# A transformer layer with 32 experts on one core: new orders in the samples' attention and the output projection, and another end of the experts' loop

**Profiler page.** How to read it: one execution, slowest core, us unless ns; L and a number is a source line. 1 busy time by engine, 2 the same in 40 slices (tenths; PEclk the granted TensorE clock), 3 DMA queues, 4 the chain that set the end, 5 groups by cost and what they waited for, 6 DMA issues and landing times. The chain is left out here.

```text
span 1481.6 us, 21870 instructions
## 1 busy us (share of the span) xinstructions
PE 1385.4 (94%) x8444; PEld 655.7 (44%) x8444; DVE 634.1 (43%) x1575; ACT 321.1 (22%) x597; POOL 85.7 (6%) x126
## 2 busy tenths in 40 slices
PE   4999999988899899999999999999999999999997
PEld 2457777777776443333333333333333333333332
DVE  1274344477773645534323423342333233323334
ACT  3013222265550231111111111111111111111110
POOL 1201000222202100000000000000000000000001
PEclk9999899999999969999999999999999999999998
DMA  9876843544516659999999999999999999999994
GB/s 334 287 269 240 320 134 96 167 144 143 188 70 223 253 215 427 428 427 428 428 427 428 428 428 428 428 428 427 428 427 428 428 427 429 427 428 427 429 428 198
DMA packets 65475, 501.73 MB, mean 339 GB/s; under 512 B 6432, under 2 KB 12500, under 8 KB 40583
## 3 DMA queue, kind: packets, MB, share of 16 engines
q1 hardware_dynamic: 55056, 463.07, 75.7%
q0 software_dynamic: 10368, 37.97, 7.6%
HBM read 495.45 MB, written 9.15 MB: 341 GB/s over the span
## 5 line engine op out<-in xcount | busy, mean ns | idle before, releaser
L1191 PE MATMUL bank_v<-arena 128*64 128x512 f32 (+13 forms) x4916 | 820.5, 467 | 48.9 <-DMA arena<-in_w_gu 27.1
L1191 PEld LDWEIGHTS bank_v<-arena 128*64 128x64 f32 (+7 forms) x4916 | 333.2, 137 | 496.9 <-issue 349.1
L1191 PE MATMUL bank_s<-arena 128*64 128x512 f32 (+2 forms) x2004 | 426.6, 507 | 9.0 <-ACT arena L1088 6.6
L1191 PEld LDWEIGHTS bank_s<-arena 128*64 128x64 f32 (+2 forms) x2004 | 181.4, 143 | 222.4 <-issue 167.9
L969 DVE TENSOR_SCALAR arena<-bank_v 128x512 f32<-128x512 f32 x32 | 22.1, 692 | 376.1 <-PE bank_v L1191 376.1
L991 DVE TENSOR_TENSOR arena<-bank_v,arena 128x512 f32<-128x512 f32 x128 | 82.5, 686 | 122.7 <-PE bank_v L1191 122.7
L1085 ACT ACTIVATE arena<-arena 128x512 f32<-128x512 f32 x32 | 20.2, 630 | 395.4 <-DVE arena L969 395.4
L1195 PE MATMUL bank_s<-const_tables,arena 128*128 128x128 f32 (+3 forms) x605 | 93.8, 286 | 5.6 <-issue 3.0
L1195 PEld LDWEIGHTS bank_s<-const_tables,arena 128*128 128x128 f32 (+3 forms) x605 | 71.6, 170 | 55.5 <-issue 37.1
L996 DVE TENSOR_TENSOR x_rows<-x_rows,arena 128x512 f32<-128x512 f32 x128 | 82.8, 688 | 2.2
L1693 DVE TENSOR_TENSOR arena<-bank_v,arena 128x288 f32<-128x288 f32 (+10 forms) x128 | 49.5, 387 | 79.9 <-PE bank_v L1191 52.5
(11 more groups left out here) (122 smaller groups left out, 623.3 us busy)
## 6 DMA issues: line engine op xcount, KB each, us to landing
arena<-in_w_gu SPq DMA_DIRECT2D x128, 2048.0 KB, 24.0
arena<-in_w_dn SPq DMA_DIRECT2D x64, 2048.0 KB, 21.9
arena<-in_w_ada SPq DMA_DIRECT2D x12, 2048.0 KB, 11.6
arena<-in_w_in SPq DMA_DIRECT2D x10, 2048.0 KB, 12.5
arena<-in_state_win_kv POOLq DMA_DIRECT2D x8, 512.0 KB, 7.3
arena<-in_w_out SPq DMA_DIRECT2D x2, 2048.0 KB, 19.9
out_win_sample<-in_state_win_kv POOLq DMA_DIRECT2D x1, 4064.0 KB, 27.8
x_rows<-in_x_prompt POOLq DMA_DIRECT2D x4, 512.0 KB, 8.7
```

Source lines behind the costliest of these rows:

```text
L1191: return pe.matmul(out, l, r, start=first, stop=last)
```

**Old kernel.**

| | before |
|---|---|
| median of 3 runs | 1483.3 us (1476.0 to 1484.73) |
| the profiled execution | 1483.44 us, span 1481.6 us, granted clock 0.98 |
| PE busy | 1385.4 us (94%) |
| DVE, ACT, POOL busy | 634.1, 321.1, 85.7 us |
| DMA | 501.73 MB, mean 339 GB/s |

**Reference program.**

```python
def _nsa(q, q_rope, br_gates, rows, q_pos, o_win, p):      # rows: 1,024 cached rows a sample, by page table
    kc = _rmsnorm(_compress(rows[:, :, 0], p['cmp_pe_k'], p['cmp_w_k']), p['k_norm_g'][0])
    vc = _compress(rows[:, :, 1], p['cmp_pe_v'], p['cmp_w_v'])
    o_cmp, p_cmp = _cmp_attention(q, kc, vc, q_pos)
    idx, valid = _select_blocks(p_cmp, q_pos, nsb)
    ...                                                     # o_sel: attention over the selected blocks of 64
    return g[..., 0:1] * o_cmp + g[..., 1:2] * o_sel + g[..., 2:3] * o_win

def _expert(xb, e, w_gu, b_gu, w_dn, b_dn):
    gu = xb @ w_gu[e] + b_gu[e]
    g = jnp.minimum(gu[..., :D_EXPERT], 7.0)
    u = jnp.clip(gu[..., D_EXPERT:], -7.0, 7.0)
    return (g * jax.nn.sigmoid(SWIGLU_ALPHA * g) * (u + 1.0)) @ w_dn[e] + b_dn[e]

# layer: _mixer_out = (sigmoid(ga) * ym + sigmoid(gb) * ya) @ w_out
x = x + gt1 * _mixer_out(h_m, mo, o_nsa, ga, gb, p)
x = x + gt2 * _moe(_rmsnorm(x, g_ffn) * (1.0 + sc2) + sh2)
```

**Patch.** In the samples' attention, the cached rows are turned in other groups (five of eight in the step ahead of `recent_out` in rounds 1 to 3), each group waits for its own rows only, the window's exponential moves behind the copy of the compressed probabilities, and the selected scores' exponentials move from `recent` to `recent_out` in rounds 0 to 2. In the output projection the first half of all three tiles comes first, and the last product is the second half of tile 1. In the loop the one-hot matrix is turned between the two halves of the down projection. At the end no barrier stands; the result's rows are multiplied with the gate once, ahead of the one-hot products, and the products are added to the rows straight from PSUM.

```diff
+        gate2y = gate2[:, 1, 0:512]
@@ pe_late
-            for half in range(2):
-                for i in (2, 0):
-                    out_half(i, half)
+            for i in ORDER:
+                out_half(i, 0)
+            out_half(2, 1)
+            out_half(0, 1)
...
-            out_half(1, 0)
+            out_half(1, 1)
             turn_rows(1, 0)
             turn_rows(1, 1)
-            out_half(1, 1)
@@ pe_block
                 for c in range(2):
+                    if c == 1:
+                        pe.wait_ge(sem("gated_ready"), e + 1)
+                        for i, (o, n) in enumerate(TILES):
+                            last = tr(ebank(6)[:, o:o + n], goh[0:n, i, :])
+                        last.then_inc(sem("spread_turning"), 1)
...
-                pe.wait_ge(sem("gated_ready"), e + 1)
-                for i, (o, n) in enumerate(TILES):
-                    last = tr(ebank(6)[:, o:o + n], goh[0:n, i, :])
-                last.then_inc(sem("spread_turning"), 1)
@@ pe_late, behind the loop
-            blocks(pe, pe_block)
+            done = blocks(pe, pe_block)
+            pe.wait_ge(sem("spread_turned"), done + 1)
+            pe.wait_ge(sem("sum_drained"), 3 * done + 1)
+            pe.sem_inc(sem("sum_seen"), 1)
+            pe.wait_ge(sem("y_gated"), 1)
+            for i in range(2):
+                o, n = TILES[i]
+                for half in range(2):
+                    hp = slice(half * CAP, (half + 1) * CAP)
+                    mm(ebank(2 * i + half)[0:n, :], GT[hp, o:o + n], ub[hp, :], True, True).then_inc(sem("tail_filled"), 1)
+            pe.wait_ge(sem("y_drained"), done + 1)
+            pe.sem_inc(sem("sum_seen"), 1)
+            combine(5, 2).then_inc(sem("tail_filled"), 1)
             barrier(pe, "pe")
-            for i in range(3):
-                combine(2 * i, i).then_inc(sem("tail_filled"), 1)
-            barrier(pe, "pe")
+
+        def turned_groups(r, part):
+            if r == 0:
+                return ([(0, 1), (1, 1), (0, 0), (1, 0)], [(2, 0), (2, 1)], [(3, 0), (3, 1)])[part]
+            return ([(0, 1), (1, 1), (2, 1), (0, 0), (1, 0)], [(2, 0)], [(3, 0), (3, 1)])[part]
@@ rounds, front
-                between(done)
-                turn(r, 1)
+                if r == 0:
+                    between(done)
+                    turn(r, 1)
+                else:
+                    turn(r, 1)
+                    between(done)
+                turn(r, 2)
                 between(done)
@@ ve_late
             bias_part(1)
+            bias_part(2)
+            residual(1, 0)
             residual(2, 1)
-            bias_part(2)
...
             rows2(1)
-            residual(1, 0)
             residual(1, 1)
...
-            blocks(ve, ve_block, 5)
-            barrier(ve, "ve")
-            for i, (o, n) in enumerate(TILES[0:2]):
-                ve.wait_ge(sem("tail_filled"), i + 1)
-                for half in range(2):
-                    hs = slice(half * 512, half * 512 + 512)
-                    tt(fin[0:n, i, hs], ebank(2 * i + half)[0:n, :], gate2[0:n, 0, hs], mul, "y_gated")
-            tt(fin[:, 1, 512:], fin[:, 1, 512:], x[:, 1, 512:], add, "y_rows_late")
-            ve.wait_ge(sem("tail_filled"), 3)
-            tt(fin[:, 2, 0:256], ebank(4)[:, 0:256], gate2q, mul)
+            done = blocks(ve, ve_block, 5)
+            ve.wait_ge(sem("y_drained"), done + 1)
+            ve.tensor_tensor(ub, yb[:, :], gate2y, mul).then_inc(sem("y_gated"), 1)
+            for i, half in ((0, 1), (1, 0), (1, 1)):
+                hs = slice(half * 512, half * 512 + 512)
+                ve.wait_ge(sem("tail_filled"), 2 * i + half + 1)
+                tt(fin[:, i, hs], ebank(2 * i + half)[:, :], x[:, i, hs], add, "y_rows")
+            ve.wait_ge(sem("tail_filled"), 5)
+            tt(fin[:, 2, 0:256], ebank(5)[:, 0:256], gate2q, mul)
@@ se_late (tile 0, half 0, goes through ACT to POOL for its addition)
+                se.wait_ge(sem("spread_turning"), e + 1)
+                se.activation(GT[:, :], ebank(6)[:, 0:NTOK], ACT.Copy).then_inc(sem("spread_turned"), 1)
                 se.wait_ge(sem("dn_filled"), 2 * e + 2)
                 se.activation(yb[:, :], ebank(4)[:, :], ACT.Copy).then_inc(sem("y_drained"), 1)
-                se.wait_ge(sem("spread_turning"), e + 1)
-                se.activation(GT[:, :], ebank(6)[:, 0:NTOK], ACT.Copy).then_inc(sem("spread_turned"), 1)
 
             blocks(se, se_block)
-            barrier(se, "se")
+            se.wait_ge(sem("tail_filled"), 1)
+            act(squares[:, 0:512], ebank(0)[:, :], ACT.Copy, "first_rows")
             barrier(se, "se")
@@ turn on PE (DVE and ACT take the groups of their kind in the same way)
-                both = (2 * part, 2 * part + 1)
-                order = [(m2, kind) for m2 in both for kind in range(2)] if part else [(m2, kind) for kind in (1, 0) for m2 in both]
-                for m2 in both:
+                for m2, kind in turned_groups(r, part):
                     pe.wait_ge(sem(f"cache_rows_{r % 2}_{m2}"), 32 * (r // 2 + 1))
-                for m2, kind in order:
@@ attention, ACT
             def recent_out(r):
-                pass
+                if r < 3:
+                    selected_exps(r)        # the exponentials that stood in recent(r); for r == 3 they stay there
...
             def score(r):
...
-                se.wait_ge(sem("win_max"), r + 1)
-                act(Sw[:, :], Sw[:, :], ACT.Exp, "win_probs", bias=st4[:, 2:3], scale=SCALE, accum_out=st4[:, 6:7])
 
             def pick(r):
                 b = got(("PTc", r))
                 act(PTc[0:NC_S, :], b[0:NC_S, 0:P], ACT.Copy, SD)
+                se.wait_ge(sem("win_max"), r + 1)
+                act(Sw[:, :], Sw[:, :], ACT.Exp, "win_probs", bias=st4[:, 2:3], scale=SCALE, accum_out=st4[:, 6:7])
```

More of the change, by code:

```diff
@@ L794, in blocks @@
                     body(e)
+            return NEXP + n
         def ve_late(ve, v, got, copy, tt, ts, stt, red, recip):
@@ L863, in ve_late @@
             bias_part(1)
+            bias_part(2)
+            residual(1, 0)
             residual(2, 1)
-            bias_part(2)
+            for t_ in (yb, GT, ohx):
+                v(ve.memset(t_, 0.0))
+            copy(ohx[0:96, 0:NEXP], K("expert_row", 96))
             rows2(0)
@@ L868, in ve_late @@
                 copy(xq[p0:p0 + 32, :], x[0:32, 2, half * 512 + c0:half * 512 + c0 + 256])
-            for t_ in (yb, GT, ohx):
-                v(ve.memset(t_, 0.0))
-            copy(ohx[0:96, 0:NEXP], K("expert_row", 96))
             residual(0, 1)
@@ L1002, in ve_block @@
                 gated_rows(e + 1).then_inc(sem("gated_ready"), 1)
-            ve.wait_ge(sem("gate2_rows"), 16 * 5)
+            ve.wait_ge(sem("gate2_rows"), 16 * 7)
             ve_block(0)
@@ L1011, in ve_late @@
                 over_rows(i)
-            blocks(ve, ve_block, 5)
-            barrier(ve, "ve")
-            for i, (o, n) in enumerate(TILES[0:2]):
-                ve.wait_ge(sem("tail_filled"), i + 1)
-                for half in range(2):
-                    hs = slice(half * 512, half * 512 + 512)
-                    tt(fin[0:n, i, hs], ebank(2 * i + half)[0:n, :], gate2[0:n, 0, hs], mul, "y_gated")
-            tt(fin[:, 1, 512:], fin[:, 1, 512:], x[:, 1, 512:], add, "y_rows_late")
-            ve.wait_ge(sem("tail_filled"), 3)
-            tt(fin[:, 2, 0:256], ebank(4)[:, 0:256], gate2q, mul)
-            tt(fin[:, 2, 0:256], fin[:, 2, 0:256], xq, add, "y_rows_late")
+            done = blocks(ve, ve_block, 5)
[7 more added lines that the diff above has]
+            tt(fin[:, 2, 0:256], ebank(5)[:, 0:256], gate2q, mul)
+            tt(fin[:, 2, 0:256], fin[:, 2, 0:256], xq, add, "y_rows")
             barrier(ve, "ve")
@@ L1030, in rms2 @@
                 if k < 2:
-                    se.wait_ge(sem("x_mixed"), k + 3)
+                    se.wait_ge(sem("x_mixed"), k + 4)
                     act(squares[0:n, :], x[0:n, i, :], ACT.Square, accum_out=ss2[0:n, i:i + 1])
@@ L1034, in rms2 @@
                     return
[L1035 to L1038, removed]
+                se.wait_ge(sem("x_mixed"), 6)
                 act(squares[0:n, 512:], x[0:n, i, 512:], ACT.Square, accum_out=ss2[0:n, i:i + 1])
@@ L1047, in rows2_turned, with rms2_begun @@
                     act(h2T[:, 4 * half:4 * half + 4, o:o + n], b[:, 0:4 * n].rearrange("p (j n) -> p j n", j=4), ACT.Copy, SD)
+            def rms2_begun(i):
+                n = TILES[i][1]
+                se.wait_ge(sem("x_mixed"), 3)
+                act(squares[0:n, 0:512], x[0:n, i, 0:512], ACT.Square, accum_out=ssa[0:n, 3:4])
+                act(ssa[0:n, 3:4], ssa[0:n, 3:4], ACT.Identity, bias=K("eps", n), scale=1.0 / D)
             rms2(0)
+            rms2_begun(1)
             rows2_turned(0)
@@ L1120, in pool_late @@
             dma(gate2[:, 0, :], bc(mod_dram[0, 5 * D:6 * D], P), "gate2_rows")
+            for half in range(2):
+                c = 5 * D + half * 512
```

(28 more changed lines are left out.)

**After the run.** Change in run time: -1.3%.

| | before | after |
|---|---|---|
| median | 1481.14 us (4 runs) | 1461.9 us (4 runs, 1460.17 to 1462.72) |
| ratio | | 0.9871 (95%: 0.9837 to 0.9905) |
| profiled execution | 1483.44 us | 1462.08 us, span 1460.3 us |
| mean granted clock of it | 0.98 | 0.987 |

The change saves 19.2 us, by the medians.

A forecast was written before the change was run, and what follows sets the result against it. The prediction took the experts' loop to be bound by weight loads, so only time before and after it could go: 6 (projection) + 3 (attention) + 2.5 (end) = 11.5 us less than 1483.3, near 1472 us, range 1463 to 1480.

The forecast's parts named there:

- the loop is bound by its weight loads and keeps its length: Experts' loop: DMA saturated at 428 GB/s, so its length stays while moved transposes cost TensorE less than 32 us of slack.
- The strongest way to the other side: Experts' loop: moved transposes hold TensorE 2 us an expert, giving about 1501 us; slower by over 1% had chance 0.04.
- the term of the attention: Samples' attention: earlier exponentials and finer cache-row waits take a quarter of TensorE's idle 4 in 40 us, saving 3 us.
- The projection's term: Output projection before the loop: about 6 us saved, from waits of 1.54 and 3.02 us and half the slow stretch.
- half of the slow stretch: Behind the projection's wait for sample rows: clock 0.51 for 6 us, costing about 3 us, half of which goes.
- The end's 2.5 us: Tail: barrier's 1.91 us becomes 0.7 us gating, Pool's 4.16 us one addition, last addition about 2 us earlier; gain 2.5 us.
- The base of the sum: Whole kernel before the change: 1483.3 us, the time from which the forecast savings were subtracted.

**Why the prediction was right in its direction and wrong in its size.**

The forecast was 1472 us, with 1463 to 1480 as its range; 1461.9 us was measured, 1.3% below the kernel before, where a gain of over 1% had been given a chance of 0.25. The main cause of the 19.2 us is that TensorE stands still less ahead of the experts' loop, in the attention (7.3 us) and in the projection (6.1 us); the new end adds about 2.5 us. With each of these put back alone, the kernel took 1469.15, 1468.05 and 1464.41 us. The three make 15.9 of 19.2 us by the medians. In the traces, where before and after are 21.3 us apart, putting them back brought 6.7, 5.7 and 2.2 us. Of what is left, 0.7 us lies ahead of the last products, where only the moved transposes differ, 2.3 us in the projection and routing and 3.6 us between the first expert's gather and VectorE's first pass over its product. These last two differ mostly by how long TensorE ran at half clock, and that also differs between runs with the same code there; how much of them belongs to the change stays open. Single runs of the kernel before lie between 1476.0 and 1487.93 us.

- That the loop is bound by its weight loads and keeps its length, held: from VectorE's first pass over the first expert's products to that over the last expert's it took 900.1 us in both traces, at 428 GB/s. The strongest way to the other side, transposes between the halves of the down projection that hold TensorE over its slack, did not occur: these transposes stood in the loop before too and were only moved, and TensorE is busy 864.66 us of the 900.1, for 866.50 before. What is won ahead of the loop thus reaches the end whole: with the old attention alone put back, the stretch from its end to the first expert's gather took 64.6 us, for 64.9 with the new one.
- The step that failed first is the term of the attention: 3 us, from the guess that a quarter of TensorE's idle time goes. It was 6.7 us in the trace, and with the old attention alone put back the kernel took 7.3 us longer. The idle time fell from 4.0 to 1.5 us in 40, over half of it. In the kernel before, the three longest waits of a round could have been read from the timeline and priced one by one:

```profile
357.64 1.09 PE L1191 MATMUL bank_v<-const_tables,arena 128*64 128x128 f32 x16 [1.20 <-DVE arena L1693]
...
361.88 2.49 PE L1191 MATMUL bank_v<-arena 128*32 128x64 f32 x76 [1.18 <-ACT arena L2188]
...
367.48 0.66 PE L1195 MATMUL bank_s<-const_tables,x_rows 128*128 128x128 f32 x4 [1.04 <-ACT x_rows L2188]
```

  In the new kernel the same round has 0.31, 0.29 and none. That is 2.8 us less waiting, and each of the three rounds came out 2.0 to 2.5 us shorter, where 3 us over all was forecast.
- The projection's term was 6 us, for two waits (for the second weight half and for the samples' rows) and half of the slow stretch behind them. In the pair of traces projection and routing took 8.0 us less: both waits shrank about as forecast, 1.54 to nothing and 3.02 to 0.37 us, and the slow stretch behind them went altogether, not by half. With the old order alone put back the kernel took 6.1 us more by the median and this stretch 5.7 us more, so by the experiment the term's size held.
- Left out of the sum was the clock in the stage behind it. In the profiled run of before TensorE ran at 0.5 of its clock, its 1.2 GHz level, over most of 24.9 us of routing and first expert, after VectorE had kept it waiting 1.70 us; the stretch from the first gather to VectorE's first pass over the first expert's products fell from 24.7 to 21.1 us. The new order of the projection does not account for it: with the old order alone put back it was 21.3 us, and in two single runs with the new order, each with one part of the new attention undone, it was 23.3 and 23.1 us. Why it was 24.7 us in that one run of before stays open. Work in the waits does move it: with the old order and products of constants put into the waits of projection and routing, the half-clock stretches disappeared and this stretch fell to 18.8 us. That the clock is a cost of its own was seen in the attention too: in a single run with the old places of the exponentials, 13 us at 0.50 followed 2.8 us in which TensorE was busy 1.23 us, and the attention took 11.0 us longer.
- The Trainium skill, TensorE: Matmul & The Clock Gate, section "What's actually happening", says that a gate passes all or half of the 2.4 GHz clock's pulses by how busy the engine has recently been. By that rule filled waits keep the clock, and the traces agree: with the waits filled it is 1.00 through projection, routing and first expert, and without them the slow stretches are at 0.50.
- The end's 2.5 us held: 3.0 in the profile. GpSimd's additions fell from 4.16 to 1.27 us and the last addition came 2.1 us earlier behind VectorE's first pass over the last expert's product, as forecast, while the wait ahead of the last products fell from 1.91 to 1.43 us and not to 0.7. With the old barrier and additions put back alone the end took 2.2 us longer than the new one; 0.7 us is left for the moved transposes, which the forecast had not counted as a gain.
- The base of the sum was a sample too. The median of 1483.3 us that the forecast started from came from three runs; with a fourth run it was 1481.14 us, and later runs of the kernel before had medians of 1480.05 and 1482.14 us. A lower edge at 1463 us left no room for all terms being low at once.

**What to carry to other kernels.**

Where a later stage is bound by transfers that start when the stage ahead of it ends, a wait of the engine on the path ahead is worth its full length, as the attention's 6.7 us were here: list the waits of one round by name and see which the new order fills, rather than guess a share. Price a wait of TensorE twice, by its length and by what the clock does behind it, and read the granted clock over the next stage as well as the next row. Two moves that each fill a wait may be needed together, and an experiment that undoes one may come out slower than undoing both, as in one run here (1477.73 us for 1469.15), where the clock fell for 13 us; take more than one run there.

**What the runs showed of the hardware that was not expected.**

Much of the spread between runs of one kernel goes with the granted clock of TensorE, on one core alone. Of the kernel before, the runs with a mean clock of 0.985 took 1477.0 to 1477.4 us, those with 0.976 or 0.977 took 1487.0 to 1487.9 us. It is not all of it: at 0.983 they took 1476.83 to 1481.96 us. The new kernel, with fewer waits, had 0.986 to 0.989 in its four runs, which stayed within 2.6 us.

The same wait is not followed by the same clock: behind 3.02 us of waiting it stood at half for 6.5 us, behind 2.96 us at the same place in a kernel with the same order there for 3.3 us, and behind a wait of 1.26 us in the attention, after TensorE had been busy 1.23 of 2.78 us, for 13 us. The Trainium skill, TensorE: Matmul & The Clock Gate, section "What's actually happening", says that the number of products that run at the low level differs between runs of one kernel; the mean clock of 0.976 to 0.985 over the runs of the kernel before agrees.

Products of constants that fill waits can pay even if some outlast their wait: with thirteen of them in four places, six of which took 5.31 us in a wait of 2.96 us, the kernel was not slower but 2.3 us faster from the attention's barrier to VectorE's first pass over the first expert's product (one trace each).
